# First norm and first recurrent block: projecting raw weighted x and multiplying the norm's root in at the reading of the banks

**Trace summary.** How to read it: one execution, slowest core, us unless ns; L and a number is a source line. 1 busy time by engine, 2 the same in 40 slices (tenths; PEclk the granted TensorE clock), 3 DMA queues, 4 the chain that set the end, 5 groups by cost and what they waited for, 6 DMA issues and landing times.

```text
span 3092.4 us, 39762 instructions
## 1 busy us (share of the span) xinstructions
PE 3022.2 (98%) x14820; PEld 2475.7 (80%) x14820; DVE 1884.4 (61%) x2820; ACT 1073.1 (35%) x1656; POOL 1613.2 (52%) x1260
## 2 busy tenths in 40 slices
PE   8999999999999999999999999999999999999999
PEld 5777888888777777778788888888878888877887
DVE  5774666666435786655634434365634468979886
ACT  4545444445312433410333333341121232224332
POOL 2443211222256622223777777725434779988886
PEclk9999999999999999999999999999999999999999
DMA  4321011011135322235322222263123446555443
GB/s 145 102 72 48 28 35 28 28 35 35 37 108 162 104 81 64 69 126 160 126 71 79 66 64 66 70 201 126 52 77 122 152 143 220 185 214 188 150 154 139
DMA packets 135664, 319.27 MB, mean 103 GB/s; under 512 B 12080, under 2 KB 38320, under 8 KB 135104
## 3 DMA queue, kind: packets, MB, share of 16 engines
q1 hardware_dynamic: 84496, 236.04, 23.6%
q10 hardware_dynamic: 50992, 80.82, 7.5%
HBM read 255.83 MB, written 60.98 MB: 102 GB/s over the span
## 4 chain that ended last, share of the span: by engine, by line
PE 90%; DVE 6%; DMA 1%; issue 1%; ACT 1%; POOL 1%; SPq 0%; ACTq 0%; DVEq 0%; POOLq 0%
PE proj_bank L236 14%; PE proj_bank L238 13%; PE proj_bank L237 13%; PE proj_bank L2494 4%; PE proj_bank L2496 4%; PE proj_bank L2495 4%; PE aux_banks L236 3%; PE aux_banks L238 2%; PE aux_banks L237 2%; PE aux_banks L3586 2%; PE aux_banks L3588 2%; PE aux_banks L3587 2%; PE aux_banks L3604 2%; PE aux_banks L3605 2%; PE aux_banks L3603 2%; PE aux_banks L795 2%
## 5 line engine op out<-in xcount | busy, mean ns | idle before, releaser
L253 POOL CAST slab_hi<-slab_raw 128x1024 fp32r<-128x1024 f32 x188 | 207.0, 1101 | 1253.4 <-PE proj_bank L238 713.7
L236 PE MATMUL proj_bank<-h_hi,slab_hi 128*128 128x512 f32 x1728 | 687.8, 398 | 10.3 <-ACT y L638 2.8
L238 PE MATMUL proj_bank<-h_hi,slab_lo 128*128 128x512 f32 x1728 | 675.2, 391 | 0.0
L237 PE MATMUL proj_bank<-h_lo,slab_hi 128*128 128x512 f32 x1728 | 674.4, 390 | 0.0
L257 POOL TENSOR_TENSOR slab_lo<-slab_raw,slab_hi 128x512 fp32r<-128x512 f32 x376 | 538.2, 1452 | 15.1
L236 PEld LDWEIGHTS proj_bank<-h_hi,slab_hi 128*128 128x128 f32 x1728 | 325.3, 188 | 89.0 <-issue 16.2
L238 PEld LDWEIGHTS proj_bank<-h_hi,slab_lo 128*128 128x128 f32 x1728 | 325.1, 188 | 69.7
L237 PEld LDWEIGHTS proj_bank<-h_lo,slab_hi 128*128 128x128 f32 x1728 | 325.6, 188 | 66.9 <-issue 2.2
L3779 POOL TENSOR_TENSOR ff_pair_lo<-ff_pair_sums,ff_pair_hi 128x512 fp32r<-128x512 f32 x168 | 260.2, 1574 | 15.3 <-ACT ff_pair_hi L3228 11.3
L2820 DVE TENSOR_TENSOR pair_results<-proj_bank,pair_results 128x512 f32<-128x512 f32 x147 | 99.6, 689 | 214.0 <-PE proj_bank L2496 213.9
L2984 POOL TENSOR_TENSOR pair_lo<-pair_sums,pair_hi 128x512 fp32r<-128x512 f32 x147 | 189.9, 1292 | 11.8
(11 more groups left out here) (503 smaller groups left out, 6778.3 us busy)
## 6 DMA issues: line engine op xcount, KB each, us to landing
slab_raw<-wts SPq DMA_DIRECT2D x190, 512.0 KB, 3.6
ffn_raw<-ffn_made SPq DMA_DIRECT2D x56, 512.0 KB, 8.8
ffn_made<-ffn_made ACTq DMA_DIRECT2D x100, 256.0 KB, 2.7
ada_w<-ada_w SPq DMA_DIRECT2D x40, 384.0 KB, 3.1
ff_pair_sums<-wts SPq DMA_DIRECT2D x28, 512.0 KB, 3.7
pair_sums<-wts SPq DMA_DIRECT2D x21, 512.0 KB, 3.7
ada_w_early<-ada_w SPq DMA_DIRECT2D x24, 384.0 KB, 3.6
ssd_decay_rows<-decay_sums ACTq DMA_DIRECT2D x16, 512.0 KB, 4.0
```

The source lines that it names most:

```text
L236: pe.matmul(bank, whi[:, slot, wk, :], hi[:, xk, cols], start=first and a == 0, stop=False)
L237: pe.matmul(bank, whi[:, slot, wk, :], lo[:, xk, cols], start=False, stop=False)
L238: mm = pe.matmul(bank, wlo[:, slot, wk, :], hi[:, xk, cols], start=False, stop=last and a == len(ks) - 1)
L253: pool.tensor_copy(whi[:, to], k.raw[:, slot]).then_inc(k.s_hi, 1)
```

**Timings so far.**

| what | value |
|---|---|
| median of three runs | 3093.38 us (3091.9 to 3097.76) |
| the profiled execution: its own time | 3094.16 us |
| its span in the trace | 3092.4 us |
| TensorE busy (PE) | 3022.2 us, 98% |
| VectorE, ScalarE, GpSimd busy | 61%, 35%, 52% |
| PE busy from 0 to 25 us | 10.49 us |
| PE busy from 25 to 32 us, granted clock | 6.38 us, 0.52 |
| PE busy from 32 to 118 us, granted clock | 86.0 us, 1.00 |
| share of the DMA engines from 32 to 50.5 us, from 50.5 to 61.4 us | 0.09, 0.89 |

**Computes.**

```python
def rmsnorm(x, g):
    xf = x.astype(jnp.float32)
    y = xf * lax.rsqrt(jnp.mean(xf * xf, axis=-1, keepdims=True) + NORM_EPS)
    return (y * g.astype(jnp.float32)).astype(x.dtype)

def first_block(x, pre_norm_g, w_in, ...):
    h = rmsnorm(x, pre_norm_g[l])
    proj = jnp.einsum('bsd,de->bse', h, w_in[l])
    q, k, v, g_attn, x_lru, g_lru = jnp.split(proj, SPLIT_POINTS, axis=-1)
    ...
    xc = causal_depthwise_conv(x_lru, conv_w[l], conv_b[l])
    hr = rg_lru(xc, w_rgate[l], b_rgate[l], w_igate[l], b_igate[l], lru_lambda[l])
    y_lru = hr.astype(x.dtype) * jax.nn.silu(g_lru)
    ...
```

**Patch.** Slabs 0 and 1 are projected from x times the norm's weight, without the root; VectorE multiplies the root in as it reads their banks. The sums of squares stand between these products on TensorE, and GpSimd makes three of the eight squares between its splits of slab 0 and slab 1. Slab 0 is loaded ahead of x. The normed tiles that all further slabs read are made afterwards and overwrite the raw ones. Slab 2 goes to two other banks, tile by tile, and the gate matmuls of block 0 stand behind slab 3 instead of behind slab 2.

```diff
-        for s in range(2):
-            one(s, s, 0, False, weights=k.first_weights)
+        one(0, 0, 0, False, weights=k.first_weights)
+        squares_by_pool(k, pool)
+        one(1, 1, 0, False, weights=k.first_weights)
...
+POOL_SQUARES = (1, 3, 5)
...
+def squares_by_pool(k, pool):
+    for n, t in enumerate(POOL_SQUARES):
+        pool.wait_ge(k.s_x[t // X_TILES], 16)
+        if t >= 4:
+            pool.wait_ge(k.s_used, t - 3)
+        pool.tensor_tensor(k.sq[:, t % 4], k.xt[:, t], k.xt[:, t], ALU.mult).then_inc(k.s_psq, 1)
...
+def start_stage(k, block, rows, tmp):
...
+    GATE_ORDER = tuple(range(2, KT)) + (0, 1)
...
+        for t, squares in enumerate(((0, 1), (2, 3, 4), (5, 6, 7), ())):
+            product(0, t, t == 0, False)
+            for n in squares:
+                sum_of(n)
         pe.wait_ge(k.s_par, 32)
         pe.wait_ge(k.s_sum, 1)
         for b in range(HALF // P):
             mm = pe.transpose(turned[:, b * P:(b + 1) * P], rows[:, b * P:(b + 1) * P], k.ident)
         mm.then_inc(k.s_sum, 1)
+        product(0, 4, False, False)
         pe.wait_ge(k.s_col, 1)
         for j in range(TT):
             mm = pe.transpose(k.aux[:, j // 4, (j % 4) * P:(j % 4 + 1) * P], k.rstd[:, j:j + 1].to_broadcast([P, P]), k.ident)
         mm.then_inc(k.s_spread, 1)
+        for t in range(5, KT):
+            product(0, t, False, t == KT - 1)
+        for n, t in enumerate(GATE_ORDER):
+            mm = product(1, t, n == 0, n == KT - 1)
+            if t >= 2:
+                mm.then_inc(k.s_used, 1)
...
+        for t in range(KT - 2):
+            high(t)
+            if t in by_act:
+                square(t)
+        square(KT - 2)
+        square(KT - 1)
+        high(KT - 2)
+        high(KT - 1)
+        act.wait_ge(k.s_var, 1)
+        act.activation(k.stat, k.stat, ACT.Sqrt).then_inc(k.s_var, 1)
+        for t in range(KT):
+            act.wait_ge(k.s_normed, t + 1)
+            if t >= 2:
+                act.wait_ge(k.s_used, KT + t - 1)
+            act.activation(k.hhi[:, t, :], tmp[:, t % 2], ACT.Copy).then_inc(k.s_high, 1)
...
+        def evacuate(s):
+            for c in range(2):
+                cols = slice(c * HALF, (c + 1) * HALF)
+                dve.wait_ge(k.s_proj, 2 * s + c + 1)
+                to = k.y[:, KT, cols] if s else k.xpad[:, 3 + c * HALF:3 + (c + 1) * HALF]
+                dve.tensor_tensor(to, k.aux[:, 2 + c, :] if s else k.bank[c][:], factor[:, cols], ALU.mult).then_inc(k.s_lru_evac, 1)
...
+        for t in range(KT - 2):
+            raw_low(t)
+        dve.wait_ge(k.s_used, KT)
         dve.tensor_copy(rows, sums).then_inc(k.s_sum, 1)
+        raw_low(KT - 2)
...
+        raw_low(KT - 1)
+        dve.wait_ge(k.s_spread, 1)
         for t in range(KT):
...
+            dve.scalar_tensor_tensor(tmp[:, t % 2], k.xt[:, t], gain(t), rb, ALU.mult, ALU.mult).then_inc(k.s_normed, 1)
             if t >= 1:
                 low(t - 1)
+            if t == 3:
+                k.vstep.settle(dve, dve.tensor_copy(factor, rb))
+            if t == 4:
+                evacuate(0)
         low(KT - 1)
+        evacuate(1)
         end(k, dve)
...
     def _(sp):
+        load_slab(k, sp, wts, 0, 0, False)
         for i in range(KT // X_TILES):
             sp.dma_start(k.xt[...], xT[...]).then_inc(k.s_x[i], 16)
-        load_slab(k, sp, wts, 0, 0, False)
         load_slab(k, sp, wts, 1, 1, False)
...
+    x_bank = lambda n, c: k.aux[:, 4 + c, :] if n == 1 else k.bank[c][:]
...
-        pe.sem_inc(s_evac, EV)
         for t in range(KT):
-            for s in range(2):
-                for c in range(2):
-                    project(k, pe, LRU_0 + s, s, c, first_bank(s, c), k.hhi, k.hlo, [t], ..., weights=k.first_weights)
-        for n in range(1, LRU_BLOCKS):
-            for s in range(2):
-                for c in range(2):
-                    pe.wait_ge(s_evac, EV + c + 1 if n == 1 and s == 0 else 4 * n + 2 * s + c + 1)
+            for c in range(2):
+                project(k, pe, LRU_0 + 2, 0, c, x_bank(1, c), k.hhi, k.hlo, [t], first=t == 0, last=t == KT - 1, counts=t == KT - 1,
+                        ready=h_ready if c == 0 else None)
+        for c in range(2):
+            pe.wait_ge(s_evac, EV + c + 1)
+            project(k, pe, LRU_0 + 3, 1, c, k.bank[c][:], k.hhi, k.hlo)
+        gates(0)
+        for n in range(2, LRU_BLOCKS):
+            for s in range(2):
+                for c in range(2):
+                    pe.wait_ge(s_evac, 4 * n + 2 * s + c + 1)
                     project(k, pe, LRU_0 + 2 * n + s, s, c, k.bank[c][:], k.hhi, k.hlo)
                 if s == 0:
                     gates(n - 1)
...
-            for c in range(2):
+            for c in range(2 if n else 0):
                 x_in(n, c)
             if n:
                 decays(n - 1)
             silu(n)
             if n:
                 root(n - 1)
```

More of the change, by code:

```diff
@@ L319, in softplus_dve, with start_place @@
     v.settle(dve, dve.tensor_tensor(out, p, relu, ALU.add))
-def pre_norm_sums_stage(k, block, src, sq, rows):
-    s_sq, s_used = k.sem("x_squared"), k.sem("x_square_used")
+POOL_SQUARES = (1, 3, 5)
+def start_place(k):
+    k.s_sq, k.s_psq, k.s_used = k.sem("x_squared"), k.sem("x_squared_by_pool"), k.sem("x_square_used")
+    k.sq = k.at("pre_sq", k.Y + 42, [P, 4, T])
+    k.xpad, k.y = k.at("lru_x", k.W, [P, T + 8]), k.at("y", k.Y, [P, 2 * KT, T])
+    k.s_lru_evac = k.sem("lru_evacuated")
+def squares_by_pool(k, pool):
[4 more added lines that the diff above has]
+        pool.tensor_tensor(k.sq[:, t % 4], k.xt[:, t], k.xt[:, t], ALU.mult).then_inc(k.s_psq, 1)
@@ L325, in pre_norm_sums_stage @@
+def start_stage(k, block, rows, tmp):
     sums, turned = k.aux[:, 5, :], k.aux[:, 4, :]
     strip = k.one64[:, 0:STRIP]
[L327 to L340, removed]
+    rb = k.aux[:, 0:2, :].rearrange("p a b -> p (a b)")
+    factor = k.at("x_rstd", k.Y + 60, [P, T])
+    early_hi, early_lo = (k.at(f"x_{n}", k.W + 32 + 8 * i, [P, 2, T], F32R) for i, n in enumerate(("hi", "lo")))
+    raw = lambda t: (early_hi, early_lo) if t < 2 else (k.hhi, k.hlo)
+    gain = lambda t: param(k, "pre_g", t)
+    by_act = [t for t in range(KT) if t not in POOL_SQUARES]
+    GATE_ORDER = tuple(range(2, KT)) + (0, 1)
+    EV = 2
+    k.h_ready = (k.s_low, KT)
+    whi, wlo = k.first_weights
@@ L342, in _, with product @@
     @block.tensor
     def _(pe):
+        def product(s, t, first, last):
+            hi, lo = raw(t)
+            pe.wait_ge(k.s_split, s + 1)
+            pe.wait_ge(k.s_low, t + 1)
+            for c in range(2):
+                cols = slice(c * HALF, (c + 1) * HALF)
+                bank = k.aux[:, 2 + c, :] if s else k.bank[c][:]
+                pe.matmul(bank, whi[:, s, t, :], hi[:, t, cols], start=first, stop=False)
+                pe.matmul(bank, whi[:, s, t, :], lo[:, t, cols], start=False, stop=False)
+                mm = pe.matmul(bank, wlo[:, s, t, :], hi[:, t, cols], start=False, stop=last)
+                if last:
+                    mm.then_inc(k.s_proj, 1)
+            return mm
@@ L344, in _, with sum_of @@
+        def sum_of(t):
+            if t in POOL_SQUARES:
+                pe.wait_ge(k.s_psq, POOL_SQUARES.index(t) + 1)
+            else:
+                pe.wait_ge(k.s_sq, by_act.index(t) + 1)
+            for c in range(2):
+                at = (2 * (t % 2) + c) * STRIP
+                mm = pe.matmul(k.aux[at:at + STRIP, 5, :], strip, k.sq[:, t % 4, c * HALF:(c + 1) * HALF], start=t < 2, stop=t >= KT - 2)
+            mm.then_inc(k.s_used, 1)
         begin(k, pe)
         pe.wait_ge(k.s_ones, 2)
-        for t in range(KT):
-            pe.wait_ge(s_sq, t + 1)
-            for c in range(2):
-                at = (2 * (t % 2) + c) * STRIP
-                mm = pe.matmul(k.aux[at:at + STRIP, 5, :], strip, sq[:, t % BUFS, c * HALF:(c + 1) * HALF], start=t < 2, stop=t >= KT - 2)
-            mm.then_inc(s_used, 1)
+        for t, squares in enumerate(((0, 1), (2, 3, 4), (5, 6, 7), ())):
+            product(0, t, t == 0, False)
+            for n in squares:
+                sum_of(n)
@@ L360, in _, with high, square @@
         mm.then_inc(k.s_spread, 1)
+        for t in range(5, KT):
[3 more added lines that the diff above has]
+            if t >= 2:
+                mm.then_inc(k.s_used, 1)
+        end(k, pe)
+    @block.scalar
+    def _(act):
+        def high(t):
+            hi, _ = raw(t)
+            act.wait_ge(k.s_x[t // X_TILES], 16)
+            act.activation(hi[:, t, :], k.xt[:, t], ACT.Copy, scale=gain(t)).then_inc(k.s_high, 1)
+        def square(t):
+            act.wait_ge(k.s_x[t // X_TILES], 16)
+            if t >= 4:
+                act.wait_ge(k.s_used, t - 3)
+            act.activation(k.sq[:, t % 4], k.xt[:, t], ACT.Square).then_inc(k.s_sq, 1)
+        begin(k, act)
+        act.wait_ge(k.s_ones, 1)
+        act.activation(k.rstd[:, 0:1], k.ones, ACT.Sqrt)
+        act.wait_ge(k.s_par, 32)
+        for t in range(KT - 2):
```

(70 more changed lines are left out.)

**Forecast.** TensorE, busy 98% of the span, was taken as the bound. Slab 4 starting near 89 us instead of 75.8 lost 13 us; with restarts of about 2.8 us each, 18 us in all: 3111 us, range 3102 to 3123.

**Outcome.** Change in run time: +0.57%.

The changed kernel takes 3111.11 us (median of five runs, 3109.57 to 3114.55) against 3093.38 us before (3091.01 to 3097.76): 17.7 us more, a ratio of 1.0057 with a 95% interval of 1.0046 to 1.0067. The profiled execution of the changed kernel took 3114.55 us, with a span of 3112.8 us, so it lies at the upper end of its runs.

The account below looks back on a forecast made before the run.

Parts of the forecast that it names:

- The load behind VectorE: Sync queue: slab 3's load waits behind two modulation loads for VectorE's later stage entry; ready near 67 us, TensorE idles some 16 us.
- The gates in front of slab 4: Block 0's gates directly before slab 4, whose bank's SiLU read follows the decays: a formerly hidden 7.6 us becomes a gap.
- The early part: First two slabs' 96 matmuls skip the root's wait: end near 40 us instead of 50.3, slab 2 near 51 instead of 61.39.
- The slow restarts: TensorE after each gap: restarting at a granted clock near 0.5 costs about 2.8 us each time.
- The sum: Slab 3's readiness, slab 3, gates and 7.6 us: slab 4 starts near 89 instead of 75.8, 13 us lost; 18 with restarts.
- The way to the other side: Slab 3 lands early and decays stay hidden: the 10.7 us stay saved, at 3083 us; faster was given 0.07.

**Why the prediction was right.**

The kernel became 17.7 us slower, and the main cause is one load in a queue that the diff does not touch. Slab 3's load stands behind two modulation loads that wait for VectorE to enter the recurrent stage; TensorE, which came to slab 3 earlier than before, sat idle for 13.8 us until slab 3 was split. Of these, 6.8 us ate the lead that the change had won and 7.0 us were lost against the kernel before; the slow restart behind the gap (1.6 us), a second gap of 7.6 us in front of slab 4 and its slow restart (1.8 us) make up the rest of the 18.0 us by which TensorE is late at the gates behind slab 6. With that load alone moved ahead, the changed kernel took 3097.3 us instead of 3111.1. The same move in the kernel before changed nothing (3095.2 against 3093.9 us), because TensorE came to slab 3 only at 64.8 us there, 4.3 us after its split.

Point by point:

- *The load behind VectorE.* Predicted was that slab 3 is ready near 67 us and TensorE idles for some 16 us; it was ready at 68.2 us, after 13.8 us of idle time. VectorE entered the stage 7.7 us later, against some 6.4 us foreseen (3.6 for a later root and 4.1 for reading the banks with the root, less a wait of 1.3 us that vanishes). That this sum came out near is in part luck: the root spread 7.0 us later (27.06 against 20.06 us), and from there to the entry VectorE took only 0.7 us more than before, not 2.8. The Trainium skill, page "DMA: Bandwidth & Descriptors", section "Anatomy of one DMA — SWDGE (gpsimd) path", which describes DMAs issued from GpSimd, says in a note that DMA engines do not wait on semaphores and that any such wait is on the issuing sequencer before dispatch. The trace agrees for the sync queue, which issues these loads: it issued nothing between 9.2 and 55.9 us, and the DMA engines' share was 0.00 from 32 to 50 us.
- *The gates in front of slab 4.* Block 0's gate matmuls now stand directly before slab 4, and the SiLU that frees slab 4's bank stands on ScalarE behind the decays, which need those gates. Predicted was a gap of 7.6 us, taken from the time between the gates' end and the first SiLU's end before; it was 7.6 us. With the SiLU put ahead of the decays alone the kernel took 3105.4 us, 5.7 us less, and the gap was gone; the rest of what it and its restart cost came back as a wait of 2.2 us for slab 6 and the slow restart behind it.
- *The early part, mis-sized.* Predicted was that slabs 0 and 1 end near 40 us and slab 2 near 51, a lead that the prediction put at 10.7 us (51 against 61.4 is 10.4). Slab 2 began at 43.4 and ended at 54.6 us, a lead of 6.8 us. TensorE started on them at 11.88 us and ran almost without a gap, but the sums of squares (5.6 us) and the root's transposes now stand between these products, and its first matmuls took 0.43 us. The root stands behind these products on TensorE and behind conversions on VectorE, so it came later too.
- *The slow restarts, mis-sized.* After each gap TensorE starts at a granted clock near 0.55. Predicted were 2.8 us each, from one slow stretch before; the slab behind the first gap took 1.6 us longer than one at full clock and that behind the second 1.8 us. Each restart has matmuls of 0.43 us and then 0.23 us. The Trainium skill, page "TensorE: Matmul & The Clock Gate", section "Wait — 56ns, not 53.3ns?", gives 426.7 ns from start to start at 1.2 GHz and 215.7 ns at 2.4 GHz for 512 columns. The trace agrees at the lower clock (0.43 us) and shows some 5% more at the upper (0.227 us).
- *The sum.* Slab 4 was to start near 89 us, 13 us late without the restarts, and two restarts of 2.8 us made 18.6, taken as 18. It started at 91.9 us against 75.7 before, 16.2 us late; without the first restart's 1.6 us that is 14.6 us, and the two restarts came to 3.4: 18.0 us, against 17.7 measured. So two errors partly cancelled: slab 3 was ready 1.3 us later than foreseen, and the restarts were 2.2 us shorter. That the forecast of 3111 us meets the measured 3111.1 to a tenth is luck. The lead's error does not enter, since the sum starts at slab 3's readiness.
- *The way to the other side,* 3083 us if slab 3 landed early and the decays were hidden, did not come even when both were arranged. With slab 3's load and the SiLU moved, the kernel took 3096.8 us, because slab 4 stood behind the next modulation loads and cost a wait of 6.4 us. With every slab load ahead it took 3091.9 us against 3094.6 for the kernel before on that chip (ratio 0.9993, interval 0.9983 to 1.0002): the lead was 6.75 us at block 1's gates and 3.4 us at block 2's, with 1.35 us of waits for VectorE and ScalarE and a stretch at half clock in between. Whether the change can be made a gain is left open.

**What to carry to other kernels.**

Before moving work of the bottleneck engine forward, look at each thing that it will now reach earlier, and at what stands in front of that thing in its own queue: a load that sits behind another load's wait starts only when that wait ends, whatever its own conditions, so its slack can go without any line of the diff touching it. When a piece of work is put elsewhere in one engine's order, walk through the other engines' orders too: here the gates moved behind slab 3 while ScalarE still had its decays in front of the read that frees the banks. Taking away one such wait uncovers the next, so a gain is worth only the distance to the second-latest chain.

**What the runs showed of the hardware that was not expected.**

TensorE's granted clock fell to its lower level, 1.2 GHz, while the engine was busy. In the changed kernel with every slab load ahead and the SiLU first, TensorE waited 0.85 us, ran twelve matmuls of one column each, waited 0.5 us and went on at 0.23 us a matmul; at about 98.4 us the granted clock fell to 0.53, with TensorE busy throughout, and stayed there until 101.9 us. In the kernel before the same twelve matmuls ran without those waits, and the granted clock stayed at 1.00 (102.2 to 105.7 us). That the waits made the difference is not shown by a run of its own.

GpSimd and VectorE slow each other. In the kernel before GpSimd's two subtractions of a slab took 2.49 us while VectorE had next to nothing to do, and 4.38 us beside VectorE's tiles in the changed kernel (25.25 to 29.63 us); VectorE's three convolution steps took 3.93 us alone and 6.39 us beside a split, whose own two subtractions took 4.37 us there. So in these kernels a split that moves next to VectorE's work lengthens both.
